# Seven edits to a decoder step: paired scores, another order of the experts, a gather that skips, a fifth place of weights

### Which function is being tuned?

```python
h = rms_norm(x, g1) * (1 + sc1) + sh1
q, k, v, f, u, gate_b, gate_c = split(h @ w_in)            # 1024 -> 3080
logf = log_sigmoid(f + b_forget); cum = cumsum(logf)
s = q @ k.T / 8 + cum_q - cum_k                            # causal, per head
attn = softmax(s) @ v                                      # prompt: 512 rows
# decode: the same over k_cache[page_table], v_cache[page_table] (8 x 4096 rows)
y = sum_j conv_w[j] * shift(gate_c * u, j)
x = x + ga1 * (concat(rms(attn), rms(gate_b * y)) @ w_out)
h = rms_norm(x, g2) * (1 + sc2) + sh2
# top 1 of 4 groups, top 2 of 8 experts in it (32 experts, 1024 -> 256 -> 1024)
x = x + ga2 * sum_e weight[e] * ((silu(h @ wg[e]) * (h @ wu[e])) @ wd[e])
y = rms_norm(x, g_final) * (1 + scf) + shf
```

### Which lines change?

1. **Start.** The six vector loads move from SP's queue to ACT's; `first_block` and `turn_x` are interleaved otherwise, and `turn_x(7)` stands behind `cols_done`. POOL starts on the cache after six products.
2. **Key rows.** `k_row` moves from R_t to R_cm. ACT no longer waits for `krow_out`; DVE does, before its first `taps` in step 9.
3. **Paired scores.** `score_pair(p)` forms the scores of steps 2p and 2p + 1 together after `turn(2p - 1)`: both products over 64 partitions (0 to 63 and 64 to 127), then both over 8. Maxima and exponentials follow in pairs.
4. **Late stage.** Tiles alternate between bank pairs 4, 5 and 6, 7; `second_norm` of DVE is split from `residual`; value chunks stand closer together, the decode tokens' sums and output come before the last `turn_rows`; their own value rows are added by small products over all tokens at once.
5. **Spread and gate.** The last scale, shift and gate vectors are spread between the late stage and `ranks`. The gate ga2 is applied to each expert's result by a second DVE operation in the experts.
6. **Experts.** Order `front_of(e)`, `turn_back(e - 1)`, `turn_in(e + 1)`, `back_of(e - 1)`; the loops are written out; a fifth place of weights in R_sc and R_kv; the first expert's load waits for the last key chunk. The gather's index for an empty slot lies beyond the end, and it skips it.
7. **Tail.** Two additions for each tile and no product with ga2; DVE adds the shift instead of POOL; the 8 decode tokens are laid out over 64 partitions by 128 columns, by way of DRAM and eight small loads from ACT's queue.

```diff
-        k_row = [view(R_t, i * 512, [HW]) for i in range(NT)]
+        k_row = [view(R_cm, 2088 + i * 512, [HW]) for i in range(NT)]
...
-        exp_w = [view(r, 0, [6144]) for r in (R_q, R_kv, R_w, R_cm)]
+        exp_w = [tuple(view(r, lo, [2048]) for lo in (0, 2048, 4096)) for r in (R_q, R_kv, R_w, R_cm)] \
+            + [(view(R_sc, 0, [2048]), view(R_kv, 6144, [2048]), view(R_kv, 8192, [2048]))]
...
-            return 53.3 + 0.95 * (m - V_PROMPT - len(in_step))
+            if m < NKV - NCH:
+                n = m - V_PROMPT - len(in_step)
+                return 53.0 + 0.8 * n if n < 6 else 58.0 + 0.75 * (n - 6)
+            return 64.0 + 0.5 * (m - NKV + NCH)
...
             first_block(4)
-            first_block(5)
             for k in range(KD):
                 last = nc.tensor.matmul(bank[6][:, 64 + 8 * k:72 + 8 * k], x_a[0:B, NT, k * P:(k + 1) * P],
                                         diag_s[:, :], start=True, stop=True)
             last.then_inc(S["h_psum"], 1)
-            for k in range(4, KD):
-                turn_x(k)
+            turn_x(4)
+            first_block(5)
+            turn_x(5)
             first_block(6)
             first_block(7)
+            turn_x(6)
             pe.wait_ge(S["part_ready"], 1)
...
             last.then_inc(S["cols_done"], 1)
+            turn_x(7)
...
-            def score(w):
...
+            def score_pair(p):
+
+                t, c = divmod(p, H // 2)
+                n = (t + 1) * P
+                if p:
+                    pe.wait_ge(S["p_ready"], 2 * p)
+                for i in range(2):
+                    o = i * HD
+                    nc.tensor.matmul(bank[6 + i][:, 0:n], q_t[o:o + HD, c, t * P:(t + 1) * P], k_t[o:o + HD, c, 0:n],
+                                     start=True, stop=False)
+                for i in range(2):
+                    o = i * HD
+                    own = ident[o:o + H, o + 2 * c + i:o + 2 * c + i + 1]
+                    nc.tensor.matmul(bank[6 + i][:, 0:n], own.to_broadcast([H, P]), (neg_cum, neg_cum_b)[i][:, 0:n],
+                                     start=False, stop=True).then_inc(S["s_done"], 1)
...
-            score(0)
-            score(1)
+            score_pair(0)
             for w in range(NT * H):
                 turn(w)
-                if w + 2 < NT * H:
-                    score(w + 2)
+                if w % 2 and w + 1 < NT * H:
+                    score_pair((w + 1) // 2)
...
-            out_tile(0, (3, 7))
-            out_tile(1, (1, 3))
+            out_tile(0, (1, 3, 5, 7))
+            out_tile(1, (1, 3, 5, 7))
+            gather_values(5)
+            values(2)
             turn_rows(0)
             route(0)
-            gather_values(5)
-            out_tile(2, (1, 3, 5, 7))
+            values(2)
+            gather_values(6)
+            out_tile(2, (5, 7))
             turn_rows(1)
             route(1)
-            out_tile(3, (1, 3, 5, 7))
-            gather_values(6)
+            values(2)
+            for k0 in range(0, KD, 2):
+                out_part(3, 0, k0)
+                if k0 != 4:
+                    values(1)
+            values(1)
+            sample_sums()
+            for k0 in range(0, KD, 2):
+                out_part(3, 1, k0)
+            gather_values(7)
             turn_rows(2)
+            sample_head_squares()
             route(2)
-            values(1)
+            out_samples_conv()
+            out_samples()
             turn_rows(3)
             route(3)
-            while next_v[0] < NKV:
-                values(1)
-            sample_sums()
-            out_samples_conv()
-            gather_values(7)
-            sample_head_squares()
-            out_samples()
             turn_rows(4)
             route(4)
+
+            pe.wait_ge(b_loaded[1], 16)
+            spread_narrow(0, (6, 8, 10), bank[2]).then_inc(S["expand_done"], 1)
+            for j, i in enumerate((0, 6, 7, 3, 4, 5)):
+                spread_wide(6 + j, bank[i][:, :]).then_inc(S["expand_done"], 1)
+            pe.wait_ge(S["mod_spread"], 7)
+            spread_narrow(1, (6, 8, 10), bank[2]).then_inc(S["expand_done"], 1)
+            pe.wait_ge(S["mod_spread"], 14)
 
...
+            def turn_in(e):
+                pe.wait_ge(xe_loaded[e % 4], (e // 4 + 1) * 16)
+                transpose_x(e % 4, e % 2).then_inc(S["xe_done"], 1)
+
+            def front_of(e):
+                pe.wait_ge(S["xet_ready"], e + 1)
+                pe.wait_ge(*gate_wait(e))
+                gate_up(e % WSLOTS, e % 2).then_inc(S["gu_done"], 1)
+
+            def turn_back(e):
+                pe.wait_ge(S["hid_ready"], e + 1)
+                transpose_hidden(e % 2).then_inc(S["hidt_done"], 1)
+
+            def back_of(e):
+                pe.wait_ge(S["hidt_ready"], e + 1)
+                pe.wait_ge(*down_wait(e))
+                pe.wait_ge(S["y_ready"], e + 1)
...
+            turn_in(0)
+            for e in range(NE):
+                front_of(e)
+                if e:
+                    turn_back(e - 1)
+                if e + 1 < NE:
+                    turn_in(e + 1)
+                if e:
+                    back_of(e - 1)
+            turn_back(NE - 1)
+            back_of(NE - 1)
...
-            act.wait_ge(S["krow_out"], 64)
...
+            last_samples(0, 9)
+            last_spread(0)
+            last_spread(1)
             choice_exp(1, ge[:, :, :])
+            last_spread(2)
+            last_spread(3)
+            last_spread(4)
+            last_spread(5)
             choice_exp(2, el[:, :, :])
+            last_samples(1, 16)
...
+            def gated(s, xs, e):
+
+                return V.scalar_tensor_tensor(y_e[s][:, :], bank[4 + xs][:, :], tabs[:, bass.ds(e, 1)], ga2h[:, :],
+                                              ALU.mult, ALU.mult)
+
             def weighted(s, xs, e):
-                return V.tensor_scalar(y_e[s][:, :], bank[4 + xs][:, :], tabs[:, bass.ds(e, 1)], None, ALU.mult)
-
-            def last_scale(j):
...
+            for e in range(NE):
+                xs = e % 2
+                dve.wait_ge(S["sig_ready"], e + 1)
+                hidden(xs).then_inc(S["hid_ready"], 1)
+                dve.wait_ge(S["hidt_done"], e + 1)
+                hidden_out(xs).then_inc(S["hidt_ready"], 1)
+                dve.wait_ge(S["y_done"], e + 1)
+                if e >= 4:
+                    dve.wait_ge(y_stored[e % 4], (e // 4) * 16)
+                gated(e % 4, xs, e).then_inc(S["half_ready"], 1)
+                dve.wait_ge(S["half_ready"], e + 2)
+                weighted(e % 4, xs, e).then_inc(S["y_ready"], 1)
...
+            def last_residual(t):
+                y = y_g[t][:, 0, :]
+                dve.wait_ge(yg_loaded[t], 32)
+                step(V.tensor_tensor(x_r[:, t, :], x_r[:, t, :], y, ALU.add))
+                V.tensor_tensor(x_r[:, t, :], x_r[:, t, :], y_g[t][:, 1, :], ALU.add).then_inc(S["x1_ready"], 1)
+
+            def last_norm(t):
+                dve.wait_ge(S["norm_sqrt"], t + 6)
+                step(V.reciprocal(rstd[:, t:t + 1], ssq[:, t:t + 1]))
+                y = y_g[t][:, 1, :]
+                step(V.scalar_tensor_tensor(y, x_r[:, t, :], rstd[:, t:t + 1], scf_p[:, :], ALU.mult, ALU.mult))
+                V.tensor_tensor(y, y, shf_p[:, :], ALU.add).then_inc(S["fin_ready"], 1)
+
...
-                return pool.indirect_dma_start(x_e[s][:, :], None, h2_dram, bass.IndirectOffsetOnAxis(col, 0))
+                return pool.indirect_dma_start(x_e[s][:, :], None, h2_dram, bass.IndirectOffsetOnAxis(col, 0),
+                                               bounds_check=2 * (T + B) - 1, oob_is_err=False)
...
-            for t in range(NT):
-                pool.wait_ge(S["h_row_ready"], t + 1)
-                G.tensor_tensor(y_g[t][:, 1, :], y_g[t][:, 1, :], shf_p[:, :], ALU.add).then_inc(S["fin_ready"], 1)
...
+            sp.wait_ge(S["norm_sqrt"], 5)
+            sp.wait_ge(S["sum_ready"], B)
+            gate_up(4, 4)
+            sp.wait_ge(S["mod_scaled"], 6)
+            down(4, 4)
+            for e in range(WSLOTS, NE):
+                sp.wait_ge(S["gu_done"], e - 4)
+                gate_up(e, e % WSLOTS)
+                sp.wait_ge(S["y_done"], e - 4)
+                down(e, e % WSLOTS)
```

More of the change, by code:

```diff
@@ L1843, in _ @@
                 .then_inc(S["samp_norm_dve"], 1)
+            residual(3)
+            logits(2)
+            second_norm(3)
             residual(4)
+            logits(3)
+            second_norm(4)
             logits(4)
@@ L1884, in four_experts @@
-            def four_experts(g):
-                for s in range(4):
-                    xs, e = s % 2, 4 * g + s
-                    dve.wait_ge(S["sig_ready"], e + 1)
-                    hidden(xs).then_inc(S["hid_ready"], 1)
-                    dve.wait_ge(S["hidt_done"], e + 1)
-                    hidden_out(xs).then_inc(S["hidt_ready"], 1)
-                    dve.wait_ge(S["y_done"], e + 1)
-                    if not (isinstance(g, int) and g == 0):
```

(33 more changed lines are left out.)

413 lines of the change are left out of this document (187 added, 226 removed).

### What did one profiled run look like?

One profiled execution on the slowest core, in us unless ns is written; L12 is line 12 of the kernel. 1 busy time (PEld: TensorE's weight loads), 2 busy tenths in 40 slices (PEclk: granted clock), 3 DMA queues, 4 the chain that ended last, 5 costly groups with the idle time before them and its releaser, 6 DMA issues.

```text
span 1012.1 us, 9994 instructions
## 1 busy us (share of the span) xinstructions
PE 808.6 (80%) x3858; PEld 365.5 (36%) x3858; DVE 530.2 (52%) x624; ACT 202.2 (20%) x382; POOL 266.7 (26%) x265
## 2 busy tenths in 40 slices
PE   4898998299998999897798997638888888877800
PEld 2432332134443443333334333225444444443300
DVE  2298968556596866987687651251111121111167
ACT  4200220111121124443211011201222112212121
POOL 2452214212232332321252231011222222221013
PEclk9799999689997987956688987759999999999955
DMA  8998899938886789995887665737999999999041
GB/s 349 388 411 330 302 335 412 416 108 299 302 322 229 284 316 374 396 393 209 318 337 298 251 259 198 301 125 266 411 410 412 411 412 412 412 412 376 17 195 63
DMA packets 66571, 315.56 MB, mean 312 GB/s; under 512 B 11099, under 2 KB 11143, under 8 KB 41438
## 3 DMA queue, kind: packets, MB, share of 16 engines
q1 hardware_dynamic: 39730, 160.97, 40.2%
q0 software_dynamic: 24496, 149.77, 38.5%
q10 hardware_dynamic: 2308, 4.31, 1.1%
HBM read 304.32 MB, written 14.85 MB: 315 GB/s over the span
## 4 chain that ended last, share of the span: by engine, by line
PE 63%; DMA 14%; DVE 12%; ACT 4%; issue 4%; SPq 1%; POOL 0%; ACTq 0%; POOLq 0%; DVEq 0%
PE bank L514 14%; PE bank L887 10%; PE bank L744 6%; PE bank L474 5%; PE bank L911 5%; DMA R_q<-in_w_expert_up_dram 5%; PE bank L594 2%; PE bank L593 2%; PE bank L615 2%; DVE R_kv L1434 2%; DMA out_dram<-R_t 2%; DMA R_kv<-in_cache_v_dram,kv_index 2%; DMA R_w<-in_w_in_dram 2%; PE bank L349 2%; PE bank L903 2%
## 5 line engine op out<-in xcount | busy, mean ns | idle before, releaser
L514 PE MATMUL bank<-R_h,R_w 128*128 128x512 f32 x320 | 154.6, 635 | 2.4 <-DVE R_cm L1557 2.4
L1436 DVE TENSOR_REDUCE R_sc<-R_kv 128x32 f32<-128x2048 f32 x64 | 146.3, 2286 | 2.2
L2015 POOL DMA_INDIRECT R_kv<-in_cache_k_dram,kv_index x64 | 86.6, 1354 | 212.6 <-PE bank L474 97.3
L1434 DVE TENSOR_TENSOR R_kv<-R_kv,R_m 128x2048 f32<-128x2048 f32 x56 | 127.9, 2284 | 6.7 <-DMA R_kv<-in_cache_k_dram,kv_index 6.5
L2015 POOL DMA_INDIRECT R_kv<-in_cache_v_dram,kv_index x64 | 76.8, 1199 | 197.2 <-DVE R_sc L1436 107.8
L514 PEld LDWEIGHTS bank<-R_h,R_w 128*128 128x128 f32 x320 | 62.7, 203 | 88.7 <-issue 84.2
L1864 DVE COPY R_h<-bank 128x128 f32<-128x128 f32 x32 | 9.3, 292 | 153.4 <-PE bank L903 153.4
L2061 POOL DMA_INDIRECT expert_rows_scratch<-R_h,R_m x32 | 32.1, 1003 | 213.4 <-DVE R_h L1867 213.4
L474 PE MATMUL bank<-R_kv,R_sc 128*8 128x512 f32 x512 | 76.7, 688 | 10.8 <-DMA R_kv<-in_cache_v_dram,kv_index 10.6
L1867 DVE TENSOR_SCALAR R_h<-bank,R_m 128x512 f32<-128x512 f32 x32 | 24.0, 751 | 69.3 <-PE bank L911 69.3
L744 PE MATMUL bank<-R_w,R_cm 128*128 128x512 f32 x96 | 49.6, 663 | 0.0
(11 more groups left out here) (343 smaller groups left out, 1324.5 us busy)
## 6 DMA issues: line engine op xcount, KB each, us to landing
R_cm<-in_w_ada_dram SPq DMA_DIRECT2D x19, 1024.0 KB, 9.4
R_w<-in_w_in_dram SPq DMA_DIRECT2D x12, 1024.0 KB, 12.6
R_w<-in_w_ada_final_dram SPq DMA_DIRECT2D x8, 1024.0 KB, 8.7
R_q<-in_w_expert_gate_dram SPq DMA_DIRECT2D x8, 1024.0 KB, 14.4
R_q<-in_w_expert_up_dram SPq DMA_DIRECT2D x8, 1024.0 KB, 17.4
R_q<-in_w_expert_down_dram SPq DMA_DIRECT2D x8, 1024.0 KB, 14.3
R_kv<-in_w_expert_gate_dram SPq DMA_DIRECT2D x8, 1024.0 KB, 15.2
R_kv<-in_w_expert_up_dram SPq DMA_DIRECT2D x8, 1024.0 KB, 18.2
```

The source lines that it names most:

```text
L514: last = nc.tensor.matmul(out, l, r, start=(k == 0), stop=(k == KD - 1))
L1434: V.tensor_tensor(keys[:, :, :], keys[:, :, :], spread(q, [P, CH, HW]), ALU.mult).then_inc(S["k_products"], 1)
L1436: V.reduce_sum(scores[:, b, s * CH:(s + 1) * CH, :], keys.rearrange("p r (h d) -> p r h d", h=H), AX.X)\
L2015: pool.indirect_dma_start(kv_flat[ring_slot[g]][:, :], None, k_rows if kind == "k" else v_rows, bass.IndirectOffsetOnAxis(kv_index[:, n:n ...
```

### How long did it take before?

| what | value |
|---|---|
| median of 3 runs | 1019.76 us (999.62, 1019.76, 1020.15) |
| the profiled execution | 1013.87 us |
| its span in the trace | 1012.1 us |
| PE busy | 808.6 us (80%) |
| DVE busy | 530.2 us (52%) |
| bytes moved | 315.56 MB, mean 312 GB/s |
| granted PE clock, mean | 0.867 of full speed |

### What was predicted before the run?

No single limit: PE, DVE and DMA bind in different stretches, DVE alone in the tail. Terms -2 - 15 - 10 - 12 + 5 - 36 - 10 = -80 took 1013.9 to 934 us; likeliest 936 with the median's allowance, range 912 to 966.

### Did it help?

The edit saved 7.0% of the run time.

The changed kernel takes 934.42 us (median of 4 runs, 933.53 to 941.54) against 1016.64 us (4 runs, 999.62 to 1020.15): a ratio of 0.930, 95% interval 0.916 to 0.943. The forecast was 936 us, range 912 to 966. Its profiled execution took 933.53 us with a span of 931.8, 80.3 us less than before; the sum said 80. That the sum came out is partly luck, as the stages show.

What follows compares the result with a forecast made beforehand.

Steps and rivals of the forecast that it cites:

- Start, -2 us: Start: turning groups removed or laid under ACT's copy let PE ask for weights sooner; -2 us, bounds 0 and -3.
- Key rows, -15: Before the first exponential: PE's 17.9 us wait behind the key rows' DMA goes; -15 us, bounds -8 and -18.
- Paired scores, -10: Loop: half of the full overlap gain of 24 us, less 2 us of new waits; -10 us, bounds -22 and +6.
- Late stage, -12: Loop's end to choosing: new order fills PE's waits and drops own-value products; -12 us, bounds -20 and 0.
- The stream's 8 us: Late stage: 8 us left for value chunks, 33 of which need 84 us at 412 GB/s through a ring of five.
- Router, +5: Choosing to tables: ACT's copies now delay the exponentials that DVE needs; +5 us, bounds +1 and +7.
- Experts, -36: Tables to last down product: DMA binds, one load fewer, gather halved, 248 us; -36 us, bounds -26 and -40.
- Tail, -10: Load of the rows to the end: fewer, faster DVE additions, 36 us for 46.5; -10 us, bounds -6 and -13.
- Gather does not skip: Rival, experts: they give only -26 and the time is 944 us; chance 0.22 together with pairs giving nothing.
- Pairs give nothing: Rival, loop: paired products run serially or DVE binds, 944 to 950 us; chance 0.22 together with no skip.
- cache stream binds: Rival, loop and late stage: DMA stream limits three terms to 12 us instead of 37, 959 us; chance 0.14.
- Look-ahead lost: Slower rival, loop: each of 16 pairs exposed in full, 6.4 us a pair, 1046 us; chance 0.02.

Runs made afterwards that it cites:

- b_krows: The kernel before with only the key rows' buffer moved and DVE's convolution waiting for their transfer in ACT's place: 1001.93 us.
- a_tail: The changed kernel with DVE's steps for the small tile put behind the second tile's sum and the first one's norm: 932.25 us.
- a_serial: The changed kernel with each pair's four products ordered keys 0, bias 0, bias 1, keys 1, so that neighbours cannot overlap: 947.97 us.
- a_router: The changed kernel with ACT's first exponential of the choice ahead of all copies and the second behind four of them: 931.72 us.
- a_gather_all: The changed kernel, but each empty place of an expert gathers one and the same last half row in place of none: 935.68 us.
- a_oldexp: The changed kernel with the old order of an expert's steps on PE (turning, gate and up, turning back, down): 937.25 us.

### Why the forecast held, and where it did not

- **Start, -2 us: wrong.** The first section product starts at 48.17 us for 48.82, and at 105 us the kernel is 1.7 us late: PE's granted clock is 0.93 for 0.97 from 50 to 100 us. But b_krows, with the old start, is 1.3 us late there too, and a_tail, with the new one, is not: what fell was not separated from this scatter.
- **Key rows, -15: right.** 15.5 us to the first exponential, which itself varies by 6 us among kernels with the same key rows; alone 16.0 in the trace and 12.1 by the median.
- **Paired scores, -10: right, for one of two reasons.** Taking them out costs 10.0 us. The overlap, of which I took half, is a full one (32.7 us less busy, more than the 24 I allowed, since I took the 47.6 us of the chain for the 60.6 of the products); of the other half 14 us are idle time that PE gained in the loop, 9.1 of them one wait for the last conditioning weights, where the forecast allowed 2 us of new waits. Lost look-ahead cost nothing in a_serial's trace. The loop as a whole gained 24.0: the own-value products, put in the late stage alone, and the clock were missing from the sum.
- **Late stage, -12: right in size (13.4), wrong in kind.** Waits didn't shrink, busy time did; and a stage that varies by 8.6 us leaves the size in part to chance. The stream's 8 us, left for late chunks, are the 11.3 of the rows.
- **Router, +5: right (6.0)**, and a_router takes 4.3 of it back.
- **Experts, -36: oversized, 23.5.** The step that failed is 'a skipped row moves nothing, so the gather halves': bytes did, time by 3.4 us and not 10 (a_gather_all); the proof by packets was none. The rest is mostly the end: 13.5 us behind the last weights and not 9 (both DVE operations of the expert before stand in that chain, and the last product ran at 1.2 GHz, 3.65 us for 1.95), and a first load 13 us behind the tables for 12.4. The five places came as worked out (7.6; 7.5 measured). The new order brought 4 us, as by a_oldexp PE and stream were nearly level.
- **Tail, -10: right (9.9)**; the wait for the small loads was 4.3 us where up to 2 were allowed.
- **Rivals.** "Gather does not skip" names the size that was missed, for another cause. "Pairs give nothing" and "cache stream binds" each hold in part at most: the products do overlap, and PE waits 11.3 us for value chunks, all in the late stage. "Look-ahead lost" is refuted by the time, which fell, and a_serial's trace shows none of it.

Two errors of 13 us with opposite signs (the loop's gain above pairs' 10, the experts) are why 936 met 934; a sum's agreement proves none of its terms.

### What carries over to other kernels?

Cost an edit by the wait that comes after it, and in the kernel it will stand in: the pairs' overlap took 33 us of products off PE in both kernels, PE then waited 14 us more in both, and since part of what came with it (the section products at the higher clock) was already there in the changed kernel, it gave 22 us in one and 10 in the other. When transfers shrink unevenly, ask which engine is the fullest, not how many bytes are saved. List what an edit's removed products cost in every stage that calls them.

### What did the runs show that I had not expected?

- Two fp32 products on rows 0 to 63 and 64 to 127, in different banks, take the time of one (2.08 us for 512 columns at 1.2 GHz), and so do two of 8 rows (each on its half). The order with the biases side by side on the same rows took 51.6 us for 27.9.
- Rows that an indirect DMA skips stay in the packet count (24,496 in POOL's queue with and without them) and leave the bytes (145.65 MB for 149.77).
- Which of 64 places are filled moved the stage by 6.4 us at the same bytes, with half of the DMA engines' time idle in the last 10 us of the stream.
- SP's issue of a 1 MB load takes 0.34 to 0.48 us from 642 to 691 us in the changed kernel and then 1.05 to 5.01 (2.65 of one lie on the chain above), with the stream full; no run tells what it waits for.
